# Transposing the first row block of activations before the second is ready, with twelve idle matrix products on TensorE between the two

## The chip, the cores and the metric

The kernel runs on one NeuronCore of a Trainium2 chip. The metric is device time in microseconds (us), the median of several executions; lower is better. The profile that is read here is one further execution, recorded by the hardware profiler. TensorE (PE in the profile) multiplies matrices, VectorE (DVE) and ScalarE (ACT) work on elements, SyncE (SP) issues most transfers. TensorE's clock has two levels here, 1.2 GHz (a granted clock of 0.50 in the profile) and 2.4 GHz (1.00).

## The reference

Input is a sequence of 256 tokens of 2048 channels. Two blocks follow one another. What is computed, cut to the parts that the change touches:

```python
# block 1: a state space mixer, then sparse attention, each closed by a layer norm
x = layer_norm(ALPHA * x + s5_mixer(x, ...), ln_g[0], ln_b[0])
shared = shared_kv(x, ...)                    # keys and values
x = layer_norm(ALPHA * x + nsa_mixer(x, ..., shared), ln_g[1], ln_b[1])   # ends in  y @ w_out
# block 2: two gated recurrences, then a mixture of 16384 one-row experts
xn = _rmsnorm(x, attn_norm_g)
proj = xn @ w_in
mix = concatenate([gated_rmsnorm(hgrn2(proj)), gated_rmsnorm(gated_delta(proj))])
h = x + mix @ w_out
hn = _rmsnorm(h, ffn_norm_g)
out = _rmsnorm(h + peer(hn, w_query, ...), final_norm_g)
```

Five times an activation of 256 x 2048 is about to be multiplied with a weight matrix: the result of the first layer norm, the attention output, `xn`, `mix` and `hn`. A product contracts over the partitions of the on-chip memory, so each of the five has to be turned from token rows into channel rows first.

## The kernel before

The 256 tokens are two row blocks of 128 (`TT = 2`), both held in one tile of 128 partitions: block 0 in columns 0 to 2047, block 1 in columns 2048 to 4095. The kernel is a sequence of stages. Each stage is a block in which every engine has its own hand-written list of instructions, ordered by semaphores; at the end of a stage all engines meet before the next stage begins.

`transposes` (L296) is the stage that turns such a tile. TensorE transposes 32 squares of 128 x 128 (L317) into the eight banks of the accumulator memory `ps`: bank `b` holds two channel squares (`c`) of both row blocks, so four transposes fill a bank, and the fourth raises the semaphore `full`. For each bank ScalarE then copies it out, rounded, into `dh` (L327) and raises `copied`; VectorE then subtracts that copy from the bank to get the low part `dl` (L333). These eight steps form the rest of the stage. The stage after it multiplies with weights (L267); its first weight pieces are split by ScalarE and VectorE (L221, L227), and the weights themselves have been brought in ahead by SyncE.

Four of the five calls have a `head`, which runs on the other engines in the same stage and scales the tile row block by row block, raising a semaphore once per row block; TensorE waits for both before its first transpose (`ready` is a list of one such semaphore with the value 2). The calls, in the order of the program:

- the first layer norm (`layer_norm`, L372): per row block three VectorE instructions, L365, L367 and L368;
- the attention output (L1303), with no head: `ready` is empty;
- the first norm of block 2 (L1328, head `rms_scale`): per row block one VectorE instruction, L402;
- the mixed heads (L1918, head `gated_norms`): per row block two VectorE instructions, L1901 and L1902;
- the norm before the experts (L1971, head `rms_scale`): L402 again.

The second layer norm turns nothing. `tops(w, a, b)` (L94) reads the upper 16 bits of 32-bit words as bf16 numbers, two bytes of every four.

Of the kernel before, what the change touches and what calls it, by code (L numbers as in the profile page):

```python
# [28 lines left out]
P = 128  # L29
T = 256  # L30
TT = T // P
# [7 lines left out]
BANK = 512  # L39
# [54 lines left out]
def tops(w, a, b):  # L94

    return w.bitcast(BF16)[:, 2 * a + 1:2 * b:2]
# [28 lines left out]
class Kernel:  # L125
# [170 lines left out]
    def transposes(self, src, dst, upto, head=None):  # L296


        nc, ps = self.nc, self.ps
        self.phase += 1  # L300
        full, copied = self.sem(f"turned_{self.phase}"), self.sem(f"turned_out_{self.phase}")
        with nc.Block() as block:
            @block.sync
            def _(sp):
                self.stream(sp, upto)

            ready = head(block) if head else []

            @block.tensor
            def _(pe):  # L310
                for sem, value in ready:
                    pe.wait_ge(sem, value)
                for b in range(8):
                    for c in range(2):
                        for tt in range(TT):
                            kc = 2 * b + c
                            mm = nc.tensor.transpose(ps[:, b, c * T + tt * P:c * T + tt * P + P],  # L317
                                                     src[:, tt * D + kc * P:tt * D + kc * P + P], self.ident)
                    mm.then_inc(full, 1)

            dh, dl = dst

            @block.scalar
            def _(act):
                for b in range(8):
                    act.wait_ge(full, b + 1)
                    nc.scalar.copy(dh[:, b * BANK:(b + 1) * BANK], ps[:, b, :]).then_inc(copied, 1)  # L327

            @block.vector
            def _(dve):  # L330
                for b in range(8):
                    dve.wait_ge(copied, b + 1)
                    nc.vector.tensor_tensor(dl[:, b * BANK:(b + 1) * BANK], ps[:, b, :],  # L333
                                            dh[:, b * BANK:(b + 1) * BANK].bitcast(F32), ALU.subtract)
# [2220 lines left out]
```

## Time and profile before

| what | value |
|---|---|
| median of 3 runs | 3687.61 us (3687.19 to 3689.59) |
| the profiled execution: its own time | 3688.13 us |
| the profiled execution: its span | 3686.4 us |
| TensorE busy | 3236.8 us, 88% of the span |
| VectorE busy | 2196.8 us, 60% |
| ScalarE busy | 1380.9 us, 37% |
| mean granted TensorE clock | 0.914 |

The span runs from the first to the last instruction; what lies around it is 1.7 us. A busy share is an average over all stages, and what bounds one stage has to be read from that stage. The reading of busy time, waits and clock in the timeline is in us from the start of the span.

### The profile page before, as it was taken

What the parts mean: (1) busy time and instruction counts of PE and PEld (TensorE: products, weight loads), DVE (VectorE), ACT (ScalarE), POOL (GpSimd) and SP (SyncE); (2) the same over time, 40 slices, a digit from 0 to 9 for tenths busy, and PEclk for the clock granted to TensorE, in tenths of its full rate; (3) what the DMA queues carried; (4) which work ended last, traced back from release to release, by engine and by line L of the source; (5) the groups of instructions that cost most, each with busy time, mean ns of one, the idle gap of its engine ahead of it and who ended that gap; (6) DMA issues with size and microseconds to landing.
All of it is one profiled execution on the core that took longest, in us unless ns stands there. A gap on an engine that the chain in (4) does not pass through costs nothing. (4 is left out here: it accounts for less than half of the span.)

```text
span 3686.4 us, 61641 instructions
## 1 busy us (share of the span) xinstructions
PE 3236.8 (88%) x24178; PEld 2622.0 (71%) x24178; DVE 2196.8 (60%) x3101; ACT 1380.9 (37%) x1628; POOL 34.1 (1%) x18
## 2 busy tenths in 40 slices
PE   7787989999778799783757888899999999999998
PEld 6674988898667699752756777777777777777654
DVE  8765404443565544325454579987777777777754
ACT  4232403544233444302133334554444444444443
POOL 0000000000000000000300000000000000000000
PEclk9778969999899899855888999999999999999999
DMA  5124525555005455300025445245665556655654
GB/s 191 58 95 133 199 79 187 184 197 166 2 25 181 152 197 189 115 1 9 1 75 172 126 146 175 74 150 191 198 192 192 188 192 196 195 192 188 194 194 154
DMA packets 143061, 529.41 MB, mean 144 GB/s; under 512 B 16896, under 2 KB 17664, under 8 KB 140928
## 3 DMA queue, kind: packets, MB, share of 16 engines
q1 hardware_dynamic: 140544, 514.39, 43.0%
q10 hardware_dynamic: 2304, 11.85, 0.9%
q8 instruction: 173, 2.83, 0.3%
q14 instruction: 40, 0.33, 0.0%
HBM read 521.99 MB, written 4.19 MB: 143 GB/s over the span
## 5 line engine op out<-in xcount | busy, mean ns | idle before, releaser
L227 DVE TENSOR_TENSOR mem<-mem,rounded 128x1024 bf16<-128x1024 f32 x952 | 1144.7, 1223 | 829.1 <-ACT rounded L221 823.5
L221 ACT CAST rounded<-mem 128x1024 fp32r<-128x1024 f32 x952 | 987.3, 1047 | 1268.6 <-DMA mem<-weights 438.3
L267 PE MATMUL ps<-rounded 128*128 128x256 f32 x3328 | 463.3, 292 | 51.6 <-DVE mem L227 44.4
L267 PEld LDWEIGHTS ps<-rounded 128*128 128x128 f32 x3328 | 421.3, 194 | 57.5 <-DVE mem L227 33.4
L267 PE MATMUL ps<-mem,rounded 128*128 128x256 bf16 x3328 | 428.6, 277 | 27.6 <-DVE mem L227 27.6
L267 PE MATMUL ps<-rounded,mem 128*128 128x256 bf16 x3328 | 439.6, 280 | 0.0
L267 PEld LDWEIGHTS ps<-mem,rounded 128*128 128x128 bf16 x3328 | 320.1, 99 | 77.8 <-DVE mem L227 26.4
L267 PEld LDWEIGHTS ps<-rounded,mem 128*128 128x128 bf16 x3328 | 317.7, 98 | 62.1
L2158 PE MATMUL ps<-rounded 128*128 128x512 f32 x1024 | 335.5, 441 | 2.8 <-DVE mem L2409 2.1
L2399 DVE TENSOR_TENSOR mem<-mem,ps 128x512 f32<-128x512 f32 x392 | 268.3, 685 | 68.3 <-PE ps L2158 61.6
L2158 PE MATMUL ps<-mem,rounded 128*128 128x512 bf16 x1024 | 306.9, 381 | 0.0
L2092 PE MATMUL ps<-rounded 128*128 128x256 f32 x2048 | 289.4, 288 | 13.2 <-DVE mem L227 7.5
L2092 PE MATMUL ps<-rounded,mem 128*128 128x256 bf16 x2048 | 276.6, 276 | 0.0
L2092 PEld LDWEIGHTS ps<-rounded 128*128 128x128 f32 x2048 | 260.0, 189 | 23.1 <-issue 8.9
L2158 PE MATMUL ps<-rounded,mem 128*128 128x512 bf16 x1024 | 272.3, 387 | 0.0
L2092 PE MATMUL ps<-mem,rounded 128*128 128x256 bf16 x2048 | 248.0, 273 | 2.8 <-DVE mem L227 2.8
L2158 PEld LDWEIGHTS ps<-rounded 128*128 128x128 f32 x1024 | 189.4, 189 | 58.4 <-DVE mem L2409 2.5
L2092 PEld LDWEIGHTS ps<-mem,rounded 128*128 128x128 bf16 x2048 | 199.9, 98 | 29.8 <-DVE mem L227 4.7
L2092 PEld LDWEIGHTS ps<-rounded,mem 128*128 128x128 bf16 x2048 | 187.1, 96 | 36.3
L2158 PEld LDWEIGHTS ps<-rounded,mem 128*128 128x128 bf16 x1024 | 98.9, 97 | 126.5
L2158 PEld LDWEIGHTS ps<-mem,rounded 128*128 128x128 bf16 x1024 | 78.8, 97 | 137.1 <-issue 70.8
L317 PE MATMUL ps<-mem 128*128 128x128 f32 x160 | 28.6, 362 | 99.5 <-DVE mem L402 48.0
(397 smaller groups left out, 2600.8 us busy)
## 6 DMA issues: line engine op xcount, KB each, us to landing
mem<-experts SPq DMA_DIRECT2D x512, 512.0 KB, 4.0
mem<-weights SPq DMA_DIRECT2D x440, 512.0 KB, 4.3
mem<-x_t SPq DMA_DIRECT2D x4, 512.0 KB, 10.6
mem<-x_rows SPq DMA_DIRECT2D x1, 2048.0 KB, 8.4
mem<-ln_g ACTq DMA_DIRECT2D x2, 1024.0 KB, 4.8
mem<-ln_b ACTq DMA_DIRECT2D x2, 1024.0 KB, 7.2
mem<-cmp_w_k SPq DMA_DIRECT2D x1, 2048.0 KB, 7.4
mem<-cmp_w_v SPq DMA_DIRECT2D x1, 2048.0 KB, 11.4
```

Of the source, the lines that this page charges most:

```text
L221: self.nc.scalar.copy(self.parts(c % SLOTS)[0], self.raw(c % RAW)).then_inc(self.high_done, 1)
L227: self.nc.vector.tensor_tensor(wl, self.raw(c % RAW), wh.bitcast(F32), ALU.subtract).then_inc(self.low_done, 1)
L267: mm = nc.tensor.matmul(ps[:, bank, half * 256:half * 256 + 256], a, b, start=(part == 0 and n == 0), stop=(part == PIECES - 1 and n == le ...
L317: mm = nc.tensor.transpose(ps[:, b, c * T + tt * P:c * T + tt * P + P], src[:, tt * D + kc * P:tt * D + kc * P + P], self.ident)
L2092: mm = nc.tensor.matmul(ps[:, bank, half * T:half * T + T], a, b, start=(part == 0 and n == 0), stop=(part == PIECES - 1 and n == len(KIND ...
L2158: mm = nc.tensor.matmul(ps[:, bank, :], a, b, start=(j <= WITH_UP and half == 0 and i == 2 * tt), stop=((j < WITH_UP or j == PAIRS - 1) an ...
L2399: nc.vector.tensor_tensor(y[:, a:a + BANK], y[:, a:a + BANK], ps[:, bank, :], ALU.add).then_inc(y_free, 1)
```

## The change

TensorE's list in `transposes` gets a new outer loop over the row blocks. For row block 0 it waits until the head's semaphore shows one row block ready, and transposes its 16 squares into all eight banks. Then, where the call has a head, it issues twelve products of 128 x 128 by 128 x 512 bf16 numbers, whose operands are whatever lies in the destination `dst[0]` and whose result goes to bank 7 and is used by nobody; since they overwrite bank 7, its two transposes of row block 0 are issued again. Then it waits for the second row block and transposes its 16 squares, and raises `full` once for each bank, after the second transpose of that bank. In the call without a head there are no idle products, but the order of the transposes is the new one there too. ScalarE's and VectorE's lists are the same as before.

```diff
             @block.tensor
             def _(pe):
-                for sem, value in ready:
-                    pe.wait_ge(sem, value)
-                for b in range(8):
-                    for c in range(2):
-                        for tt in range(TT):
+                for tt in range(TT):
+                    for sem, value in ready:
+                        pe.wait_ge(sem, value - TT + 1 + tt)
+                    for b in range(8):
+                        for c in range(2):
                             kc = 2 * b + c
                             mm = nc.tensor.transpose(ps[:, b, c * T + tt * P:c * T + tt * P + P],
                                                      src[:, tt * D + kc * P:tt * D + kc * P + P], self.ident)
-                    mm.then_inc(full, 1)
+                        if tt:
+                            mm.then_inc(full, 1)
+
+
+                    for _ in range(0 if tt or not ready else 12):
+                        nc.tensor.matmul(ps[:, 7, :], tops(dst[0], 0, P), tops(dst[0], 0, BANK), start=True, stop=True)
+                    if tt == 0 and ready:
+                        for c in range(2):
+                            mm = nc.tensor.transpose(ps[:, 7, c * T:c * T + P], src[:, (14 + c) * P:(15 + c) * P],
+                                                     self.ident)
```

## Rows read from the trace of the kernel before

**Rows 1.** The page: busy time by engine, and the group of the transposes.

```profile
PE 3236.8 (88%) x24178; PEld 2622.0 (71%) x24178; DVE 2196.8 (60%) x3101; ACT 1380.9 (37%) x1628; POOL 34.1 (1%) x18
...
L317 PE MATMUL ps<-mem 128*128 128x128 f32 x160 | 28.6, 362 | 99.5 <-DVE mem L402 48.0
```

**Rows 2.** Timeline, layer norm stage: start, duration, engine, line, count, idle before.

```profile
332.15 2.29 DVE L368 TENSOR_TENSOR mem<-mem 128x2048 f32<-128x2048 f32 x1
...
338.19 2.29 DVE L368 TENSOR_TENSOR mem<-mem 128x2048 f32<-128x2048 f32 x1
...
340.53 6.00 PE L317 MATMUL ps<-mem 128*128 128x128 f32 x32 [22.06 <-DVE mem L368]
341.68 0.59 ACT L327 CAST rounded<-ps 128x512 fp32r<-128x512 f32 x1 [14.40 <-PE ps L317]
...
345.71 2.49 DVE L333 TENSOR_TENSOR mem<-ps,rounded 128x512 bf16<-128x512 f32 x4 [0.16 <-ACT rounded L327]
```

**Rows 3.** Timeline, first norm of block 2, to the next stage's first products.

```profile
1212.01 4.74 DVE L402 SCALAR_TENSOR_TENSOR mem<-mem 128x2048 f32<-128x2048 f32 x2
...
1216.81 6.47 PE L317 MATMUL ps<-mem 128*128 128x128 f32 x32 [31.66 <-DVE mem L402]
...
1222.84 1.94 DVE L333 TENSOR_TENSOR mem<-ps,rounded 128x512 bf16<-128x512 f32 x3 [0.16 <-ACT rounded L327]
...
1227.48 2.07 PE L267 MATMUL ps<-rounded 128*128 128x256 f32 x8 [4.20 <-DVE mem L227]
```

**Rows 4.** Timeline, mixed heads stage.

```profile
1888.21 2.29 DVE L1902 TENSOR_TENSOR mem<-mem 128x2048 f32<-128x2048 f32 x1
...
1892.86 2.29 DVE L1902 TENSOR_TENSOR mem<-mem 128x2048 f32<-128x2048 f32 x1
...
1898.69 3.73 DVE L333 TENSOR_TENSOR mem<-ps,rounded 128x512 bf16<-128x512 f32 x6 [0.16 <-ACT rounded L327]
```

**Rows 5.** Timeline, norm before the experts.

```profile
2006.17 4.74 DVE L402 SCALAR_TENSOR_TENSOR mem<-mem 128x2048 f32<-128x2048 f32 x2 [4.45 <-DMA mem<-ffn_norm_g]
...
2014.44 3.88 DVE L333 TENSOR_TENSOR mem<-ps,rounded 128x512 bf16<-128x512 f32 x6 [0.16 <-ACT rounded L327]
```

**Rows 6.** Timeline, attention output (the call with no head).

```profile
1085.50 5.57 PE L317 MATMUL ps<-mem 128*128 128x128 f32 x32 [2.70 <-PEq L1125]
...
1089.80 3.10 DVE L333 TENSOR_TENSOR mem<-ps,rounded 128x512 bf16<-128x512 f32 x5 [0.16 <-ACT rounded L327]
```

**Rows 7.** Windows of 1 us: stretch, length, TensorE busy (instructions), granted clock, DMA.

```profile
345.00:346.00 1.00, 1.00 (x10) 0.86 0.00 0
...
1089.00:1090.00 1.00, 1.00 (x9) 0.81 0.00 0
...
1096.00:1097.00 1.00, 1.00 (x8) 0.60 0.80 66
...
1222.00:1223.00 1.00, 1.00 (x8) 0.75 0.00 0
...
1232.00:1233.00 1.00, 1.00 (x8) 0.63 0.65 246
...
1898.00:1899.00 1.00, 1.00 (x10) 0.83 0.00 0
...
2014.00:2015.00 1.00, 1.00 (x9) 0.80 0.00 0
```

**Rows 8.** Timeline of TensorE alone, products 512 columns wide, four to a row.

```profile
274.85 1.93 PE L876 MATMUL ps<-mem,rounded 128*128 128x512 bf16 x4
276.58 1.27 PE L876 MATMUL ps<-rounded,mem 128*128 128x512 bf16 x4
...
278.62 1.04 PE L876 MATMUL ps<-mem,rounded 128*128 128x512 bf16 x4
279.50 1.07 PE L876 MATMUL ps<-rounded,mem 128*128 128x512 bf16 x4
280.20 1.28 PE L876 MATMUL ps<-rounded 128*128 128x512 f32 x4
```

## The prediction

> **What bounds the kernel now.** I read the page first: TensorE is busy for 88% of the span, and the 160 transposes, 32 in each of five stages, are a group of 28.6 us in front of which TensorE stood idle for 99.5 us, mostly for the scaling instructions of the heads [rows 1]. So the change works in five short stages in which TensorE isn't the bound for most of the time. What bounds each I then read in the timeline.
>
> In the layer norm stage VectorE finishes row block 0 at 332.15 + 2.29 = 334.44 and row block 1 at 340.48; TensorE starts at 340.53; the last VectorE subtraction ends at 345.71 + 2.49 = 348.20 [rows 2]. Between 334.44 and 340.48 row block 0 lies ready and nobody turns it: that gap of 6.04 us is what the change can use. The part on the path after it is 348.20 - 340.48 = 7.72 us. Once it is over, every engine meets and the next stage begins, so each us of it is a us of the kernel.
>
> The same two numbers for the others. First norm of block 2: the pair of scalings takes 4.74, so block 0 is ready at 1214.38 and block 1 at 1216.75, gap 2.37; the end is at 1224.78, so the tail is 8.03 [rows 3]. Mixed heads: gap 1895.15 - 1890.50 = 4.65, tail 1902.42 - 1895.15 = 7.27 [rows 4]. Norm before the experts: gap 2.37, tail 2018.32 - 2010.91 = 7.41 [rows 5]. The attention output has no gap; from TensorE's start to the end it takes 1092.90 - 1085.50 = 7.40 [rows 6].
>
> The windows show the clock: in all five TensorE starts at 0.50. The window in which it rises is a mix of 0.50 and 1.00, and that gives the moment (0.86 in the window from 345 is 0.28 us low and 0.72 high): 345.28, 1089.38, 1222.50, 1898.34 and 2014.40 [rows 7], which is 4.75, 3.9, 5.7, 3.1 and 3.4 us after TensorE's first transpose (each starts 0.05 after the head; the mean is 4.2). I call this delay r. Where it falls in a stage isn't the kernel's choice, as far as these rows show.
>
> **The change part by part.** The price of a transpose comes from two of these rows. If one takes x at the low clock and x/2 at the high one, the first norm's 6.47 us, 5.69 of them low, give x = (5.69 + 2 x 0.78)/32 = 0.227, or 0.204 if the mean length of one, 0.36 [rows 1], is taken off the high part for the last one to finish; the layer norm's 6.00, 4.75 of them low, give the same 0.227 and 0.204 [rows 2, 3, 7]. I take 0.213 and 0.107, between the two.
>
> An idle product is not in the trace, but its nearest rows are products of the same width and type: four take 276.58 - 274.85 = 1.73 at the low clock, 0.43 each, and 279.50 - 278.62 = 0.88 at the high one, 0.22 each [rows 8]. I take these. The bounds: the densest four at the high clock are 0.175 each (279.50 to 280.20) [rows 8], the widest is 0.43 for all.
>
> TensorE's new way to the second row block, from its first transpose: 16 transposes at the low clock are 3.41. With r = 4.2 the next 0.79 us hold 1.8 idle products; the other 10.2 take 2.24; the two repeated transposes 0.21. Sum 6.65. With r = 3.1 it is 6.1, with r = 5.7 it is 7.4 (5.3 products low, 6.7 high). This is later than row block 1 is ready in every one of the four: the gaps are 6.04, 2.37, 4.65 and 2.37. So the new wait never holds TensorE for long, and what sets the stage is the row of idle products: the head start that row block 0 gives is spent on them, and in three of four stages more than that.
>
> The rest, from the first transpose of row block 1: two transposes at the high clock start 0.107 apart; the copy of a bank began 0.29 after four low-clock transposes had been started and run (341.68 against 340.53 + 4 x 0.213) [rows 2]. At the high clock I take 0.47 to the first copy. The copy is 0.59, the step to VectorE 0.03. Then VectorE is the bound, as it is today once the clock is up: 0.62 for each bank (2.49/4, 3.73/6) [rows 2, 4], eight banks 5.03 with a first one of 0.69. Tail 6.12; before it was 7.27 to 8.03, where TensorE's low clock set the pace of the first banks. So the faster turning gives about 1.5 us, and the eight subtractions cover the rest.
>
> New time from row block 0 being ready to the end: 0.05 + 6.65 + 6.12 = 12.82 (12.3 to 13.55 by r). Before: gap plus tail. Layer norm 13.76, so -0.94. First norm of block 2 10.40, so +2.42. Mixed heads 11.92, so +0.90. Norm before the experts 9.78, so +3.04. Together +5.4.
>
> The attention output has no head, so nothing is overlapped and nothing idle is issued, yet its order changes: the first bank is full after 18 transposes, not after 4. That is 16 x 0.213 = 3.41, two more at the low clock and the step to the copy, 4.13; then 0.59, 0.03 and 5.03: 9.78 against 7.40, +2.4 (+2.0 if the clock is up by then). Today the turning of later banks covers most of the copies' work; that cover is gone.
>
> The next stage: before, TensorE starts again cold or gets cold just after its start. In the first norm's next stage it starts at 1227.48 and the clock rises at 1232.74 [rows 3, 7], 5.3 us; after the attention output it fell at 1096.2 [rows 7]. The clock stayed high at most 5.1 us past the last transpose (1091.07 to 1096.2) [rows 6, 7]. After the change TensorE ends 16 transposes some 2 us into the tail of 6.12 and starts again 2.7 us behind its end (1227.48 - 1224.78) [rows 3]: idle for 6.9 us where it was 4.2. So it begins each next stage at the low clock, and r comes again. A low us costs about half a us (0.43 against 0.22 a product). I count +0.4 for all five, within -2 and +2.5.
>
> What costs nothing: the two waits in place of one; VectorE's second row block scaled while TensorE reads the first, since that row block is no longer last (0.6 us of delay would be hidden in the layer norm, where it is closest, and 4 us where the gap is 2.37). Nothing on the transfer queues moves: SyncE's stream is ahead and no transfer is issued later than its stage.
>
> Sum: 5.4 + 2.4 + 0.4 = +8.2 us. On the profiled execution's 3688.13 this is 3696.3; that execution is 0.5 above the median, so 3695.8 on the median. I predict 3696.
>
> The Trainium skill speaks of a closer spacing, in "TensorE: Matmul & The Clock Gate", Back-to-back issue gap: a stream of weight loads and products 512 wide is said to run at about 131 ns a product. The rows here show 0.22 for it at the high clock [rows 8], so the measurement decides; by the page's figure the twelve would end about 1 us sooner in each of the four stages, an estimate, and the sum would be about +4.
>
> **The rivals.** First, the idle products are denser or the clock rises early. At 0.175 a product each of four stages is 0.5 us shorter, sum +6.2; with r = 3.1 everywhere it is +6.1; both together +4. All this is within 0.2% (7.4 us, about what a measurement of this kernel can tell from no change). For it: r was 3.1 and 3.4 in two of five. Against it: the mean of five. Time 3692 to 3695.
>
> Second, on the other side: the idle products hold the clock up into the next stage. Place: the first products behind each of the four stages. Price: 5.3 low us in the first norm's next stage cost half, 2.6; four of them 10, and the sum would be -2, 3686, not slower. It decides if the clock outlives 6.9 us of idleness. Against it: it never outlived more than 5.1. And it would be free only there; even idle products that cost nothing at all would leave the sum near -1 (layer norm -1.5, mixed heads -1.1, the two others -0.7 and -0.1, attention output +2.4).
>
> That the change doesn't do what it says, because TensorE can't start on row block 0 alone, I give no chance: the head's last instruction for each row block raises the semaphore, once after 334.44 and once after 340.48 in the layer norm [rows 2].
>
> Third, a late clock: r = 5.7 in all four adds 0.7 each, +11, 3699, and more if the next stages' clocks come late as well.
>
> **How the numbers follow.** The forecast, +7.4 to +10: 0.52. Third rival, above +10: 0.08. First rival, +3 to +7.4: 0.34 (0.10 for the denser products, 0.24 for the early clock). Second: 0.05, all but 0.01 of it within 0.2%. A gain over 0.2% that I don't see: 0.01. So slower 0.60, same 0.38, faster 0.02. The forecast's own range is 3695 to 3698; the range to hold the time 8 times in 10 takes in the first rival's 3692 and the third's 3699: 3691.5 to 3699.5.
>
> **What would show it right or wrong.** Right: TensorE starts its transposes 0.05 after the first scaled row block; 12 products 512 wide take 2.6 to 4 us behind the first 16; the first copy comes 7 us or so after TensorE's start in four stages and 4 in the attention output; the subtractions then run back to back, 0.62 each. From the first row block to the end about 12.8 in each of four. The clock is 0.50 when the next stage's products begin. Wrong: a wait for row block 1 behind the idle products, a product spacing other than 0.22 and 0.43, a tail much shorter or longer than 6.1, or a clock of 1.00 at the next stage's first products.

## The result, and the profile after

The changed kernel takes 3694.51 us (median of 20 runs, 3689.48 to 3699.49) where the kernel before takes 3687.26 (20 runs beside them): a ratio of 1.0019, interval 1.0012 to 1.0026. That is 7.25 us slower, just under 0.2%, and the interval reaches to both sides of that bound. The forecast was +8.2 and 3696, the range 3691.5 to 3699.5. Beside the last two experiments one execution of the kernel before, and in the last one execution of its kernel, took over 5500 us, in a slow state, and are left out of the medians.

The profiled execution of the changed kernel took 3697.71 us, 3.2 above its median. Its timeline, the columns as in [rows 2] (start, duration, engine, line, count, idle before); the copies are L336 now and the subtractions L342. First the layer norm, then the attention output, the first norm of block 2, the mixed heads and the norm before the experts:

```profile
333.13 2.29 DVE L377 TENSOR_TENSOR mem<-mem 128x2048 f32<-128x2048 f32 x1
335.48 3.67 PE L317 MATMUL ps<-mem 128*128 128x128 f32 x16 [15.70 <-DVE mem L377]
339.17 2.29 DVE L377 TENSOR_TENSOR mem<-mem 128x2048 f32<-128x2048 f32 x1
339.38 3.24 PE L324 MATMUL ps<-rounded 128*128 128x512 bf16 x11 [0.22 <-issue]
339.38 0.14 PEld L324 LDWEIGHTS ps<-rounded 128*128 128x128 bf16 x1 [0.28 <-issue]
339.81 0.14 PEld L324 LDWEIGHTS ps<-rounded 128*128 128x128 bf16 x1 [0.28 <-issue]
340.23 0.14 PEld L324 LDWEIGHTS ps<-rounded 128*128 128x128 bf16 x1 [0.28 <-issue]
342.68 1.91 PE L317 MATMUL ps<-mem 128*128 128x128 f32 x16
343.10 4.01 ACT L336 CAST rounded<-ps 128x512 fp32r<-128x512 f32 x8 [14.52 <-PE ps L317]
343.71 4.87 DVE L342 TENSOR_TENSOR mem<-ps,rounded 128x512 bf16<-128x512 f32 x8 [2.25 <-ACT rounded L336]
351.28 2.08 PE L267 MATMUL ps<-rounded 128*128 128x256 f32 x8 [6.70 <-DVE mem L227]
...
1086.20 6.30 PE L317 MATMUL ps<-mem 128*128 128x128 f32 x32 [3.28 <-PEq L1134]
1090.30 4.01 ACT L336 CAST rounded<-ps 128x512 fp32r<-128x512 f32 x8 [9.77 <-PE ps L317]
1090.92 4.87 DVE L342 TENSOR_TENSOR mem<-ps,rounded 128x512 bf16<-128x512 f32 x8 [5.27 <-ACT rounded L336]
...
1215.01 4.74 DVE L411 SCALAR_TENSOR_TENSOR mem<-mem 128x2048 f32<-128x2048 f32 x2
1217.41 3.68 PE L317 MATMUL ps<-mem 128*128 128x128 f32 x16 [29.44 <-DVE mem L411]
1221.31 2.64 PE L324 MATMUL ps<-rounded 128*128 128x512 bf16 x11 [0.22 <-issue]
1224.00 1.91 PE L317 MATMUL ps<-mem 128*128 128x128 f32 x16
1225.04 4.87 DVE L342 TENSOR_TENSOR mem<-ps,rounded 128x512 bf16<-128x512 f32 x8 [5.29 <-ACT rounded L336]
1232.60 2.08 PE L267 MATMUL ps<-rounded 128*128 128x256 f32 x8 [6.69 <-DVE mem L227]
...
1894.24 2.29 DVE L1911 TENSOR_TENSOR mem<-mem 128x2048 f32<-128x2048 f32 x1
1896.59 3.68 PE L317 MATMUL ps<-mem 128*128 128x128 f32 x16 [22.09 <-DVE mem L1911]
1903.23 1.91 PE L317 MATMUL ps<-mem 128*128 128x128 f32 x16
1904.27 4.87 DVE L342 TENSOR_TENSOR mem<-ps,rounded 128x512 bf16<-128x512 f32 x8 [3.08 <-ACT rounded L336]
...
2014.01 4.74 DVE L411 SCALAR_TENSOR_TENSOR mem<-mem 128x2048 f32<-128x2048 f32 x2 [4.46 <-DMA mem<-ffn_norm_g]
2016.42 3.67 PE L317 MATMUL ps<-mem 128*128 128x128 f32 x16 [13.94 <-DVE mem L411]
2022.87 1.91 PE L317 MATMUL ps<-mem 128*128 128x128 f32 x16
2023.91 4.87 DVE L342 TENSOR_TENSOR mem<-ps,rounded 128x512 bf16<-128x512 f32 x8 [5.16 <-ACT rounded L336]
```

The change does what it says: TensorE starts at 335.48, 0.05 after row block 0 is scaled (333.13 + 2.29), and the 16 transposes are over when VectorE is still at row block 1, which is ready at 341.46. But TensorE comes to row block 1 only at 342.68, behind the idle products (one of the twelve records is missing in the trace). The steps after it are the same in each of the four stages with a head: the first copy 0.42 behind the first transpose of row block 1, eight copies in one run, and eight subtractions back to back, 4.87, where [rows 2 to 6] show the first ones waiting for the turning. In the attention output the first copy begins 4.1 us after the first transpose, and VectorE has waited 5.27.

The windows of the same kernel (stretch, length, TensorE busy, granted clock, DMA): the rises within the transposes and two of those behind them.

```profile
340.00:341.00 1.00, 1.00 (x5) 0.67 0.00 0
...
354.00:355.00 1.00, 1.00 (x10) 0.85 0.84 315
...
1091.00:1092.00 1.00, 1.00 (x8) 0.71 0.00 0
...
1221.00:1222.00 1.00, 0.78 (x5) 0.86 0.00 0
...
1238.00:1239.00 1.00, 1.00 (x9) 0.82 0.73 295
```

The clock rises 5.2 us after TensorE's first transpose in the layer norm, 5.4 in the attention output and 3.9 in the first norm (340.66, 1091.58, 1221.28), and in the next stages it is low at the first product and rises 3.0 and 5.8 us after it (354.3 against 351.28; 1238.36 against 1232.60).

From row block 0 being scaled (in the attention output: from TensorE's first transpose) to the end of the last subtraction, in us, for this kernel and those of the experiments that the table needs:

| kernel | layer norm | attention output | first norm | mixed heads | norm before experts | sum |
|---|---|---|---|---|---|---|
| before | 13.76 | 7.40 | 10.40 | 11.92 | 9.78 | 53.3 |
| forecast | 12.82 | 9.78 | 12.82 | 12.82 | 12.82 | 61.1 |
| changed | 13.16 | 9.59 | 12.55 | 12.61 | 12.41 | 60.3 |
| no idle products | 12.31 | 9.60 | 9.67 | 10.93 | 9.21 | 51.7 |
| 24 idle products | 15.65 | 9.60 | 15.28 | 15.40 | 16.11 | 72.0 |
| row block 0 first, old order in attention output | 12.31 | 7.47 | 9.68 | 10.93 | 9.19 | 49.6 |

The five stages of the changed kernel give 7.1 of the 9.5 us by which its span is longer (3695.9 against 3686.4). The rest lies between them and behind them, and isn't explained; single executions of one kernel differ by more than that.

The first row of the table isn't fixed either: with the old order a stage's length depends on when the clock rises in it. In the run with products off the path (below), which leaves the order in the five stages as it was, they took 14.08, 7.89, 10.54, 11.96 and 10.32, 54.8 in all, 1.5 more than in the trace that the prediction read. With row block 0 first and no idle products the four stages agree to 0.02 us in the two kernels of the table.

### The profile page after: what moved, and what is told of

Read it like the earlier page. It is cut to its first block and busy times, and to the rows that moved or that the text cites. A ratio compares the mean times of both kernels' runs of the same rounds, so it can differ in the third digit from the quotient of the medians.

```text
span 3695.9 us, 61682 instructions
## 1 busy us (share of the span) xinstructions
PE 3233.0 (87%) x24163; PEld 2615.7 (71%) x24234; DVE 2193.9 (59%) x3101; ACT 1378.3 (37%) x1628; POOL 34.1 (1%) x18
## 5 line engine op out<-in xcount | busy, mean ns | idle before, releaser
L227 DVE TENSOR_TENSOR mem<-mem,rounded 128x1024 bf16<-128x1024 f32 x952 | 1143.9, 1223 | 833.0 <-ACT rounded L221 827.5
L2408 DVE TENSOR_TENSOR mem<-mem,ps 128x512 f32<-128x512 f32 x392 | 268.3, 684 | 68.2 <-PE ps L2167 61.7
L2167 PE MATMUL ps<-mem,rounded 128*128 128x512 bf16 x969 | 294.4, 381 | 3.7
```

What stands on the lines that cost most here:

```text
L227: self.nc.vector.tensor_tensor(wl, self.raw(c % RAW), wh.bitcast(F32), ALU.subtract).then_inc(self.low_done, 1)
L2167: mm = nc.tensor.matmul(ps[:, bank, :], a, b, start=(j <= WITH_UP and half == 0 and i == 2 * tt), stop=((j < WITH_UP or j == PAIRS - 1) an ...
L2408: nc.vector.tensor_tensor(y[:, a:a + BANK], y[:, a:a + BANK], ps[:, bank, :], ALU.add).then_inc(y_free, 1)
```

## The experiments

Each run is compared with the kernel before, run on the same chip beside it.

**No idle products.** The new order in all five stages; the twelve products and the two repeated transposes are left out.

```diff
-                    for _ in range(0 if tt or not ready else 12):
-                        nc.tensor.matmul(ps[:, 7, :], tops(dst[0], 0, P), tops(dst[0], 0, BANK), start=True, stop=True)
-                    if tt == 0 and ready:
-                        for c in range(2):
-                            mm = nc.tensor.transpose(ps[:, 7, c * T:c * T + P], src[:, (14 + c) * P:(15 + c) * P],
-                                                     self.ident)
```

> The new order without the twelve idle products and without the two repeated transposes, in all five stages. Theory (the idle products lie on the path, each at its own length): from row block 0 being scaled to the last subtraction the four stages with a head take about 12.3, 9.7, 10.9 and 9.7 us (changed kernel 13.2, 12.6, 12.6 and 12.4), the attention output stays at 9.6; the sum is 8 us under the changed kernel and 1 us under the kernel before, 3686. Rival (the idle products are partly paid back by a higher clock in the stage that follows): the four stages end as early, but the low stretches behind them get longer, and the time stays less than 4 us under that of the changed kernel, 3691 or more.

Measured: 3684.93 us against 3685.20 before, ratio 0.9998 (0.9989 to 1.0007). So it is 7.5 us under the changed kernel, 7.25 + 0.27, and the stages are 8.6 us shorter. Its timeline, layer norm and first norm:

```profile
332.58 3.68 PE L317 MATMUL ps<-mem 128*128 128x128 f32 x16 [15.67 <-DVE mem L369]
338.61 3.67 PE L317 MATMUL ps<-mem 128*128 128x128 f32 x16 [2.36 <-DVE mem L369]
339.95 4.87 DVE L334 TENSOR_TENSOR mem<-ps,rounded 128x512 bf16<-128x512 f32 x8 [1.40 <-ACT rounded L328]
...
1214.05 5.61 PE L317 MATMUL ps<-mem 128*128 128x128 f32 x32 [29.42 <-DVE mem L403]
1218.78 4.88 DVE L334 TENSOR_TENSOR mem<-ps,rounded 128x512 bf16<-128x512 f32 x8 [2.40 <-ACT rounded L328]
```

In the layer norm both halves run at the low clock, 3.67 each, and yet the stage is shorter than with the idle products: the subtractions last 4.87 either way. The theory holds for the stages. Of the rival's payback the medians show nothing (8.6 us in the stages, 7.5 in the time), but the two intervals leave the 7.5 open by some 4 us either way, and the low stretches at the heads of the five next stages do sum to 22.6 us here against 21.2 in the changed kernel.

**24 idle products.**

```diff
-                    for _ in range(0 if tt or not ready else 12):
+                    for _ in range(0 if tt or not ready else 24):
```

> The changed kernel with 24 idle products instead of twelve. Theory: twelve more at the high clock, 0.22 us each, so 2.6 us more in each of the four stages with a head, 10.6 us in all, 3705. Rival (what costs is the late start of the second row block as such, or the order, and the products run beside other work): less than 4 us more, under 3699.

Measured: 3723.76 us against 3685.20, ratio 1.0107 (1.0092 to 1.0123), 31 us more than the changed kernel's +7.25. The stages did what was expected, +11.7 (table). The other 20 us were not expected by either theory. They lie in the loop over the experts, hundreds of us behind the last transpose: seven rounds, each read from one 48th addition of L2408 to the next, take 938 us in all where they take 917.5 in the changed kernel. Its timeline, TensorE alone, first norm and the head of a round:

```profile
1220.54 5.36 PE L324 MATMUL ps<-rounded 128*128 128x512 bf16 x23 [0.23 <-issue]
...
2983.60 0.81 PE L2167 MATMUL ps<-rounded 128*128 128x512 f32 x2
2984.25 0.27 PE L2101 MATMUL ps<-rounded 128*128 128x256 f32 x1
2986.98 0.99 PE L2101 MATMUL ps<-rounded 128*128 128x256 f32 x7 [2.46 <-issue]
```

The 23 recorded products take 5.36, 0.226 each at the high clock (the last one's own 0.38 taken off). The gap of 2.46 us behind the round's first product has no releaser. That question is taken up below, under the products off the path.

**The new order in the attention output alone**, on the kernel before: `transposes` takes the new loop where `ready` is empty, the old one else.

```diff
+                if ready:
                     for sem, value in ready:
                         pe.wait_ge(sem, value)
...
+                else:
+                    for tt in range(TT):
+                        for b in range(8):
...
```

> The kernel before with the new order in the attention output alone, the call with no head. Theory: that stage takes 9.6 us from the first transpose to the last subtraction where it took 7.4, the other four stay, 3689.5. Rival (the order costs nothing there, since the copies and subtractions catch up): 7.4 to 8 us, 3687.3.

Measured: 3685.35 us against 3685.20, ratio 1.0001 (0.9992 to 1.001): 2.2 us lie within that interval, so the time decides nothing. The timeline does:

```profile
1083.61 5.85 PE L328 MATMUL ps<-mem 128*128 128x128 f32 x32 [2.71 <-PEq L1137]
1088.34 4.87 DVE L345 TENSOR_TENSOR mem<-ps,rounded 128x512 bf16<-128x512 f32 x8 [5.28 <-ACT rounded L339]
```

From the first transpose to 1093.21 it is 9.60 us, where [rows 6] gave 7.40; the rival's 7.4 to 8 isn't there. The old order, in the kernels without added products behind it, took 7.40, 7.47 (row block 0 first, below) and 7.89 (products off the path); the new one took 9.59 or 9.60 in all four traces that have it. So its price is 1.7 to 2.2 us, by when the clock rises in the old order.

**Row block 0 first, no idle products, old order in the attention output.** The two edits above together.

```diff
+                if ready:
+                    for tt in range(TT):
+                        for sem, value in ready:
+                            pe.wait_ge(sem, value - TT + 1 + tt)
...
+                else:
                     for b in range(8):
...
```

> Row block 0 first in the four stages with a head, no idle products, and the old order in the attention output. Theory: the gains of the overlap alone, 1.5, 0.7, 1.0 and 0 us against the kernel before, 3684, some 3 us under it. Rival (the clock at the start of the next stages takes it back, since TensorE now ends earlier and idles longer): 3687 or more.

Measured: 3682.64 us against 3685.20, ratio 0.9991 (0.9982 to 1.0), with 3.7 us less in the five stages. So the overlap alone is worth some 2.6 us, at the edge of what can be told.

**Holding the clock.** On that kernel, idle products where TensorE stands still: behind the last transpose, two for each of banks 0 to 5 when VectorE has subtracted the bank (a new semaphore, `freed`), and nine at the head of the next stage (the second part of the diff, in `multiply`, once behind each call of `transposes`).

```diff
+                for b in range(6):
+                    pe.wait_ge(freed, b + 1)
+                    for _ in range(2):
+                        nc.tensor.matmul(ps[:, b, :], tops(src, 0, P), tops(src, 0, BANK), start=True, stop=True)
...
+        for _ in range(9 if self.hold else 0):
+            nc.tensor.matmul(ps[:, 7, :], tops(act[0], 0, P), tops(act[0], 0, BANK), start=True, stop=True)
```

> Row block 0 first without idle products ahead of row block 1, old order in the attention output, and idle products where TensorE otherwise stands still: behind the last transpose, two 512 wide products into each of banks 0 to 5 once VectorE has subtracted that bank, and nine more at the head of the next stage, before its first weights are split. Theory (a low us at the head of a next stage costs about half a us, and the idleness of 4 to 9 us ahead of it is what lowers the clock): the clock reads 1.00 at the first products of all five next stages, the low 21 us go, 10 us under the kernel with row block 0 first alone, 3672 where the kernel before takes 3685. Rival (the next stages are set by splitting and transfers of weights at their head, not by TensorE): the clock is high and the time falls by less than 3 us.

Measured: 3705.30 us against 3689.64, ratio 1.0039 (1.0025 to 1.0053): slower. The clock was up at the first products of four of the five next stages; behind the norm before the experts it fell while TensorE waited for `sub_keys`. The time went to the experts' loop again: rounds of 136 to 137 us.

The same on the kernel before, with its order of transposes:

> The same idle products behind the last transpose and at the head of the next stage, on the kernel before with its order of transposes. Theory: 10 us under the kernel before, 3675. Rival: within 3 us of it, 3682 to 3688.

Measured: 3710.85 against 3689.64, ratio 1.0053 (1.0039 to 1.0067), rounds of 136 to 138.

Only the products behind the last transpose (60 products in the program instead of 105), and only those at the head of the next stage (45), one execution each:

> As the first, but only the products behind the last transpose. Theory: TensorE still stands still for some 3 us to the next stage's first product, and in most of the five stages the clock falls before it or just behind it, so less than half of the 10 us is gained. Rival (the clock outlives 3 us): it reads 1.00 in the first 3 us of every next stage, and the full gain is there.

> As the first, but only the nine products at the head of the next stage. Theory: TensorE is idle for some 5 us before them, so they start at 1.2 GHz or fall to it, nine take up to 3.9 us where 2.7 are free and delay the first real product by about 1 us, while the clock rises that much sooner: within 3 us of the kernel with row block 0 first alone. Rival (they do the same work as the tail): 10 us under it.

Measured: 3681.37 and 3682.91, each one run against 3689.64; rounds of 131 to 132 in both. With the tail alone the clock was still up 3 us into the next stage behind the layer norm and the first norm, and fell behind the other three. The two times lie 8.3 and 6.7 us under the kernel before, where the two theories, on top of the 2.6 us of row block 0 first alone, allow at most 7.6 and 5.6. Single executions of one kernel differ by more than that, so one run each decides neither theory.

**Products off the path.** Three kernels with 104 or 105 more products had slow rounds, those with 45 to 60 didn't. To part what the products do from where they put the code, 105 small ones stand here on the kernel before, in TensorE's long wait for the mixed heads:

```diff
+                for _ in range(105 if self.phase == 5 else 0):
+                    nc.tensor.matmul(ps[:, 0, 0:P], tops(dst[0], 0, P), tops(dst[0], 0, P), start=True, stop=True)
```

> The kernel before with 105 extra products of 128 x 128 x 128, whose results nobody uses, put where TensorE waits 26 us for the mixed heads, so off every path; nothing else is changed. What is tested is why the kernels with 104 and 105 extra products lost 2 to 5 us in each round of the experts' loop, far behind the change. Theory (the place of the loop in TensorE's instruction stream: 210 instructions further on, each jump back to its first instruction costs a fetch): the rounds take 136 us where they took 131, with a gap of 3 to 5 us at the head of each, and the time is some 30 us over the kernel before. Rival (the loss came from what the products did, by the clock or the banks): rounds of 131 us and a time within 3 us of the kernel before.

Measured: 3720.34 us against 3686.34, ratio 1.0087 (1.0072 to 1.0102). The mixed heads stage itself ended as before, 11.96 after row block 0. Weight loads at the head of a round, first in this kernel, then in the kernel before:

```profile
3251.02 0.40 PEld L2160 LDWEIGHTS ps<-rounded 128*128 128x128 f32 x2
3253.77 0.19 PEld L2094 LDWEIGHTS ps<-rounded 128*128 128x128 f32 x1 [2.35 <-issue]
3256.58 1.38 PEld L2094 LDWEIGHTS ps<-rounded 128*128 128x128 f32 x7 [2.62 <-issue]
```

```profile
3230.20 0.40 PEld L2158 LDWEIGHTS ps<-rounded 128*128 128x128 f32 x2
3231.66 1.01 PEld L2092 LDWEIGHTS ps<-rounded 128*128 128x128 f32 x8 [1.05 <-issue]
```

One load, then 2.6 us of nothing, then the other seven; before, one wait of 1.05 and all eight. Nothing on the loop's path was changed, so its place in TensorE's stream costs this.

The trace also lists the packets that bring instructions, 16 KB each, on queue q8. One of them moves between the first load and the second (here from 3254.26 to 3255.22). The DMA view of the stretch from 3253.77 to 3256.58 has it:

```profile
q8 instruction: 1, 0.02, 2.1%
```

Four kernels have such gaps (this one, 24 idle products, and the two that hold the clock with 105 products), 24 in all, one at each of the six jumps back to the loop's head. In each of the 24 one such packet moves, and the next load begins 1.25 to 1.60 us after its end. In the last gap of this kernel the packet came 1.27 us behind the first load where it came 0.4 to 0.5 behind it in the others, and the gap was 3.86 us instead of 2.5 to 2.9. The kernel before has the packet too, 0.4 to 0.5 us behind the first load, but there the next loads run on while it moves. The profile puts many of these gaps down to VectorE's L227, but the next load follows the end of an L227 by anything from 0.03 to 6.4 us, so that isn't the wait.

**The held clock with the loop moved on.** The kernel of the first clock run with 23 more small products in the same wait, so that the loop lies 128 products (256 instructions, a weight load and a product each) behind its place in the kernel before.

```diff
+                for _ in range(23 if self.phase == 5 else 0):
+                    nc.tensor.matmul(ps[:, 0, 0:P], tops(dst[0], 0, P), tops(dst[0], 0, P), start=True, stop=True)
```

> Row block 0 first without idle products ahead of row block 1, idle products behind the last transpose and at the head of the next stage, old order in the attention output, and 23 more small products in TensorE's 26 us wait for the mixed heads, so that the experts' loop lies 256 instructions further on than in the kernel before, not 210. Theory (the place of the loop cost what the held clock had gained): rounds of 131 us again, the stages as in the run without the 23, and a time some 10 to 13 us under the kernel before. Rival (any added instructions cost it): rounds of 136 us, and a time 15 us over the kernel before.

Measured: 3680.26 us against 3686.34, ratio 0.9983 (0.9974 to 0.9992). The rounds are back at 131 us. Its timeline, first norm and the head of the next stage, and windows at the heads of four next stages:

```profile
1211.66 2.89 PE L342 MATMUL ps<-mem 128*128 128x512 bf16 x11
1215.38 2.20 PE L250 MATMUL ps<-rounded 128*128 128x512 bf16 x9 [0.84 <-PEq L306]
1217.78 1.22 PE L270 MATMUL ps<-rounded 128*128 128x256 f32 x8 [0.20 <-DVE mem L227]
```

```profile
347.00:348.00 1.00, 0.90 (x7) 1.00 0.00 0
...
1088.00:1089.00 1.00, 0.82 (x7) 1.00 0.00 0
...
1892.00:1893.00 1.00, 0.81 (x7) 1.00 0.00 0
...
2010.00:2011.00 1.00, 1.00 (x3) 0.50 0.96 324
```

```profile
2009.88 3.48 PE L250 MATMUL ps<-rounded 128*128 128x512 bf16 x9 [5.57 <-DMA mem<-sub_keys]
2013.00 1.31 PE L270 MATMUL ps<-rounded 128*128 128x256 f32 x8
```

The first eight real products take 1.22 where the changed kernel's took 2.08. Behind the norm before the experts (the last two lines) TensorE waits 5.57 us for `sub_keys` ahead of the nine idle products, and most of them run at the low clock; the first real product comes at 2013.00, when it is up. This kernel is faster than the kernel before; the gain of 6.1 us, 3 to 10 by the interval, is about half of the 10 to 13 expected. Over row block 0 first alone (2.6 us) it is 3.5 us, which the two intervals don't tell from nothing. Its profiled execution was 13 us under the median of the kernel before, but it was also the fastest of its runs, so that isn't the size.

The traces tell more than the medians of what the clock is worth. From the last subtraction of one of the five stages to row block 0 of the next being scaled (the attention output's first transpose) there are four stretches. Together they take 1629.3 to 1634.1 us in the seven kernels that don't hold the clock, mean 1631.5, and 1623.3 to 1626.8 in the five that do, mean 1624.3. The low clock at the heads of the next stages in them, from the first real product to the rise, sums to 16.9 us in the mean of the seven and 1.6 in that of the five. So 15.3 low us fewer go with 7.2 us less, 0.47 each, which speaks against the rival of the first clock run, that splitting and transfers set these stages. The stretch behind the fifth stage, up to the experts' loop, isn't shorter with the held clock (136.1 us in the mean against 135.0).

## Why the prediction was right, point by point

**The way to the second row block.** Forecast 6.65 from TensorE's first transpose, by r between 6.1 and 7.4. Measured 7.20, 6.59, 6.64 and 6.45 in the order of the program (342.68 - 335.48; 1224.00 - 1217.41; 1903.23 - 1896.59; 2022.87 - 2016.42), mean 6.72. Its dependence on r is borne out: 7.20 goes with a rise 5.2 us after the first transpose, the others with 3.6 to 4.0; the prediction's own rule gives 7.1 and 6.4 to 6.5 for these. It was later than row block 1 in all four. The idle products were 0.43 at the low clock (339.81 - 339.38) and 0.226 at the high one; the denser 0.175 of the first rival didn't come, nor did the 131 ns that the prediction quoted from the Trainium skill's "TensorE: Matmul & The Clock Gate", Back-to-back issue gap. With 24 of them the stages grew by 2.9 us each in the mean for twelve more, 2.6 being twelve at the high clock; the norm before the experts, where the clock rose late, by 3.7.

**The tail.** Forecast 6.12, measured 5.9 in each of the four stages (343.71 + 4.87 - 342.68). The eight subtractions are 4.87, 0.61 each, and the first copy comes 0.42 behind the first transpose, not 0.47. In the sum this is the largest of the small misses: 0.2 in each of four stages, and the same in the attention output, 9.59 against 9.78. The misses of the way, +0.55 to -0.2, nearly cancel.

**The attention output.** +2.2 against +2.4, in the changed kernel and alone on the kernel before, and it goes away when the old order is put back (7.47). Against the other traces of the old order it is as little as 1.7. What [rows 6] showed, copies and subtractions under the turning, was the cover that was lost.

**The next stage.** Forecast +0.4. TensorE was idle for 6.7 us (1232.60 behind 1224.00 + 1.91) in three of five, as forecast (6.9), for 6.0 behind the attention output and for 9.0 behind the norm before the experts, where the first product waits for `sub_keys`; and every next stage began at the low clock. But the low stretches behind the five first products sum to 21.2 us, where before they were 21.4 (of which [rows 3, 7] showed 5.3): nothing gained, nothing lost. The price of a low us, about half a us, is borne out: 0.47 by the four stretches between the stages, in twelve traces. By the medians the held clock gained only 3.5 us over row block 0 first alone, which isn't clear of noise, where half of the 21 to 23 low us would be over 10; where the rest went isn't settled.

**The rivals.** The third, a late clock, came in one stage (the layer norm, 5.2 us) and was outweighed. The second, the clock held into the next stage by the idle products, didn't come where the change puts them. The runs with products behind the last transpose show it can be done there. Without any idle product the change is worth -0.3 us (ratio 0.9989 to 1.0007), as the forecast said of free ones (near -1).

**Sum.** 7.1 us in the stages against 7.8 forecast for them, 7.25 by the medians, with some 2.6 us of noise either way, against 8.2. How close the first pair lies is in part luck: against the stages of the kernel before in the run with products off the path it is 5.5, because the clock rose later there. The side of 0.2% on which the time lies can't be told from the interval.

The Trainium skill's "TensorE: Matmul & The Clock Gate", Part 1: The HAM clock gate, has activity as what releases the clock and idleness as what lowers it. The runs agree: in the layer norm the clock rose at 340.66, during the idle products, where without them it stayed low through both row blocks, and it had fallen again by the next stage, 6.7 idle us later. What the rule leaves open is whether the engine that gets the higher clock sets the end of the stage; here VectorE did.

## What to carry to other kernels

Before an engine is warmed up, look at who ends the stage: with the subtractions at 0.61 us a bank, transposes at half the clock are already fast enough, and warm-up work ahead of them is simply added to the path. Warm-up work has a chance where the engine has nothing else to do and what follows is bound by it: here the stretches behind got 7 us shorter, and how much of that reaches the time isn't settled. When an order is changed in a shared helper, look at the callers that get the order without the overlap: here one call of five paid some 2 us for nothing. And when many instructions are added anywhere ahead of a long loop, compare the length of its rounds before judging the edit.

## What the runs showed of the hardware that was not expected

The place of a loop in TensorE's instruction stream can cost more than the edit that moved it. With 208 to 210 instructions more ahead of it (a weight load and a product for each added one), the weight loads stood still for 2.6 to 5.2 us in all at each of the six jumps back to the head of the experts' loop; with none, 90 to 120 or 256 more it was 0.1 to 1.7 us. Behind 21 of the 24 long gaps the clock also fell to 0.50 (in the kernel with products off the path, in the windows from 3257 to 3259). Over the rounds of the loop it was 20 to 30 us.

That the place does it is shown by the run with products off the path and by the one that moved the loop on. That the long gap is a wait for instructions follows from the packet of 16 KB in each of the 24 and the 1.25 to 1.60 us from its end to the next load; the trace doesn't say for which engine a packet is. The Trainium skill's "Runtime: NRT & Kernel Launch", Instruction fetch mechanics, says that instructions come in blocks of 256 and that a taken branch whose target isn't at hand has to wait for a fetch. The runs agree with a block edge just behind the loop's head: the gap lies behind the second load of a round with 208 instructions more and behind the first with 210, and 256 more bring the old rounds back. That the blocks are 256 long is not shown here, since no other distance of that size was run.
